# Four of the eight scaled tiles of the first norm, moved from VectorE to GpSimd in a two-block float32 kernel on one Trainium2 core

## The chip, the cores and the metric

One core of one Trainium2 chip runs the whole kernel. The metric is the device time of one launch in microseconds (us). Its engines are named as the profile names them: PE (TensorE), DVE (VectorE), ACT (ScalarE), POOL (GpSimd) and SP, whose queue issues most of the transfers.

## The reference, cut to what matters

Two model blocks follow one another on a latent of 512 tokens by 1024 channels, with a context of 256 tokens. Only the entry of the first block is touched:

```python
def rms_norm(x, g):
    xf = x.astype(jnp.float32)
    y = xf * lax.rsqrt(jnp.mean(xf * xf, axis=-1, keepdims=True) + EPS)
    return (y * g.astype(jnp.float32)).astype(x.dtype)

def modulate(h, shift, scale):
    return h * (1 + scale) + shift

hx = modulate(rms_norm(x, g_pre_mix[layer]), sh_m, sc_m)
hc = modulate(rms_norm(ctx, g_pre_mix[layer]), csh_m, csc_m)
... = project(hx, w_in[layer], ...)      # and of hc
```

With channels on partitions, a tile of the normed latent is `X * root * a + shift`: `root` is the same for all channels of a token, and `a = (1 + scale) * g` and `shift` are one number per channel.

## The kernel before, in words

Every engine has its own program, written out by hand in the order in which it runs, and semaphores tie the programs together. The latent lies channels first as eight tiles of 128 channels by 512 tokens (`X[:, kt, :]`, kt 0 to 7), the context as eight tiles of 128 by 256 (`Xc`). All float32 products of the big layers are made as three float32r products: weights and inputs are each split into a high part (a rounded copy, by ACT) and a low part (the rest, by DVE).

The part around the change is the start of the program, some 60 us:

- SP loads constants, the modulation weights (`mfirst`, `wraw`), `X`, `Xc` and the first units of `w_in`.
- DVE makes ten rows of the modulation in 20 passes (`first_modulations`, L1925, a multiply and sum of two 128x1024 tiles), then the gains (`a_mix`, `a_ctx`, signalled by `m_gain`), then the first four scaled tiles (`scaled(0, X, "a_mix", (0, 1, 2, 3))`), then the last four passes, then the sum that gives the shift columns (L1979, signalled by `m_cols`), then the low part of the first `w_in` unit (`split_lo`, L628).
- ACT squares the tiles of `X` (L1248), PE sums them over channels with a matrix of ones (`squares_total`, L724), ACT makes the root `rstd` from the sum (L1276, L1278, signalled by `n_rs`). The same follows for the context, between them the high part of `w_in` unit 0 (`split_hi`, L621).
- A scaled tile is one DVE instruction of the helper `stt` (L1869): `X[kt] * a * rstd` into one of the four buffers of `tb`, counted by `n_t`. ACT adds the shift and rounds it into the high part of `H` (`high`, L1253, which waits with `wait_tile`, counted by `n_hi`). DVE then makes the low part, `(tile + shift) - high`, into `H` (`low`, L1869, counted by `n_h`). `lows` does that for several tiles and, after each but the first, calls `scaled` for tile kt + 3, since its buffer is free by then. After five lows DVE makes the low part of `w_in` unit 1, and then the lows 5 to 7.
- PE multiplies unit 0 by the tiles of `H` as they come, three products for each tile (L638, 15 products for tiles 0 to 4, then nine for 5 to 7), then unit 1 (24 products), then both units with the context (48 products).

ACT runs `high` for tiles 0 to 3, then `split_hi` of unit 1, then the root of the context (L1293, L1295), then `high` for tiles 4 to 7. POOL has nothing to do before the first rotary swap at 111 us. After PE's start on `H` the rest of the 22 `w_in` units, attention, retention and the feed-forward layers follow.

Of the kernel before, what the change touches and what calls it, by code (L numbers as in the profile page):

```python
# [20 lines left out]
F32 = mybir.dt.float32  # L21
F32R = mybir.dt.float32r
ALU = mybir.AluOpType
ACT = mybir.ActivationFunctionType

P = 128
D = 1024
KT = D // P
L = 512
# [93 lines left out]
def build(nc, xT, ctxT, cols, mats, w, rope, rdist, crow, mod_x, mod_w, mod_c, posT, fw, fwout, decay, fwd4, inv, out):  # L123
    def sb(name, at, shape, dt=F32):
        return nc.alloc_sbuf_tensor_at(name, shape, dt, offset=BASE + at)

    with ExitStack() as stack:
        BASE = (nc.sbuf_base + 63) // 64 * 64
        K = 1024
# [13 lines left out]
        X = sb("X", o_x, [P, KT, L])  # L143
# [8 lines left out]
        o_r = o_h + 32 * K  # L152
# [3 lines left out]
        rstd = sb("rstd", o_t + 4 * K, [P, L])  # L156
        rstdc = sb("rstdc", o_t + 16 * K, [P, LC])
        accc = sb("accc", o_t + 17 * K, [P, LC])
        tb = sb("tb", o_t + 6 * K, [P, 4, L])
        acc = sb("acc", o_t + 14 * K, [P, L])  # L160
        rtmp = sb("rtmp", o_t + 18 * K, [P, L])

        posb = sb("posb", o_r + 58 * K, [2 * BANDS + 1, L])
        fwb = sb("fwb", o_r + 60 * K, [HYF, 3, HYF])
        fa = sb("fa", o_r + 61 * K, [HYF, L])
# [85 lines left out]
        def der(name, i=0, n=1):  # L251
            return dert[:, DER[name] + i:DER[name] + i + n]

        def sem(name):
            return stack.enter_context(nc.semaphore(name))
# [4 lines left out]
        s_x = sem("s_x")  # L260
# [27 lines left out]
        n_sq, n_acc, n_ss, n_rt = sem("n_sq"), sem("n_acc"), sem("n_ss"), sem("n_rt")  # L288
        n_rs, n_hi, n_h, n_x = sem("n_rs"), sem("n_hi"), sem("n_h"), sem("n_x")
        n_t = sem("n_t")  # L290
        n_fin = sem("n_fin")
        n_y = sem("n_y")
        m_cols = sem("m_cols")
        m_gain = sem("m_gain")
# [121 lines left out]

        def wait_tile(eng, k, kt):

            eng.wait_ge(n_t, KT * k + kt + 1)

        def acc_of(k):

# [801 lines left out]
        def _(act):  # L1224
            own = Own(act, s_act)
            SC = nc.scalar
# [23 lines left out]
            def high(k, kt, dst, shift, n=L):  # L1250

                wait_tile(act, k, kt)
                SC.activation(dst, tb[:, (k * KT + kt) % 4, 0:n], ACT.Identity, bias=shift).then_inc(n_hi, 1)  # L1253

            def mod_col(chunk, kt, which=0):

# [63 lines left out]
            for n in range(22):  # L1320
# [40 lines left out]
                elif n in (16, 17):  # L1361
                    act.wait_ge(s_rd, 16)
                    for t in range(NPAIR):
                        d = n - 16
                        ins = SC.activation(qd[:, d, t, :], rd[:, 2 + d, :], ACT.Exp, scale=der("lg_p", 4 * d + t))
# [76 lines left out]
            for e in range(2):  # L1442
                _, other = head_rows(e)
                SC.activation(K2[other, e, :], KA[other, :], ACT.Identity, scale=0.0,
                              bias=colt[other, COL["sel"]:COL["sel"] + 1]).then_inc(a_kh, 1)
# [260 lines left out]
            def half_highs(first, last):  # L1706

                for i in range(first, last):
                    act.wait_ge(n_t, 6 * KT + i + 1)
                    SC.activation(H[:, 0, i % KT, half_of(i)], tb[:, i % 4, 0:HL], ACT.Identity,  # L1710
                                  bias=mod2_col(3, i % KT)).then_inc(n_hi, 1)

# [75 lines left out]
        @block.gpsimd  # L1788
        def _(pool):
            own = Own(pool, s_pool)  # L1790
            PL = nc.gpsimd

            def sums(k, n=L, kts=range(KT)):

                for kt in kts:
                    if kt == KT - 1 and k in LAST_ON_PE:
                        continue
                    q = k * KT + kt
                    pool.wait_ge(n_sq, q + 1)
                    if kt == 0:  # L1800
                        if k > 2:
                            pool.wait_ge(n_ss, totals(k - 1))
                        PL.tensor_copy(acc_of(k), sqb[:, q % 2, 0:n]).then_inc(n_acc, 1)  # L1803
                    else:
                        pool.wait_ge(n_acc, acc_base(k) + kt)
                        PL.tensor_tensor(acc_of(k), acc_of(k), sqb[:, q % 2, 0:n], ALU.add).then_inc(n_acc, 1)  # L1806

            def half_swap(n):

                pool.wait_ge(q_ev, n + 1)  # L1810
                if rope_count(n) >= 2:
                    pool.wait_ge(q_done, rope_count(n) - 1)
                if n == NQR + 1:
                    pool.wait_ge(r_qd, 2)
                for block in range(4):
                    to, of = block * HALF, (block ^ 1) * HALF
                    ins = pool.dma_start(moved_tile(n)[to:to + HALF, :], RU[of:of + HALF, n % 2, 0:L])  # L1817
                    ins.then_inc(q_mv[n % 2], 16)

            for n in range(NV, NG):  # L1820
                half_swap(n)
            pool.wait_ge(w_done, ORD["w_in"] + 10)
            PL.memset(S[:, 0, 0, :, :], 0.0).then_inc(s_zero, 1)
            PL.memset(S[:, 1, 3, :, :], 0.0).then_inc(s_zero, 1)
            pool.wait_ge(s_rd, 16)
            pool.wait_ge(m_arg, 1)
            for h in range(8):
                PL.tensor_scalar(Dm[:, h, :], rd[:, 0, :], der("lg_f", h), None, ALU.mult)
                own(PL.tensor_scalar(dtmp[:, :], rd[:, 1, :], der("lg_b", h), None, ALU.mult))
                ins = PL.tensor_tensor(Dm[:, h, :], Dm[:, h, :], dtmp[:, :], ALU.add)  # L1830
                if h < 7:
                    own(ins)
            ins.then_inc(r_u, 1)
            half_swap(NQA)
            half_swap(NQA + 1)
            pool.wait_ge(r_e, 1)
            PL.tensor_tensor(Dm[:, :, :], Dm[:, :, :], ident[:, :].unsqueeze(1).to_broadcast([P, 8, P]),
                             ALU.add).then_inc(r_dm, 1)
            for n in range(NQA + 2, NQR + 2):
                half_swap(n)  # L1840
            for t in range(NPAIR):
                if t == 0:
                    pool.wait_ge(w_done, ORD["w_in"] + 22)
                elif t == 1:
                    pool.wait_ge(r_pv, 8)
                else:
                    pool.wait_ge(a_st, 12 * (t - 1))
                for e in range(2):
                    _, other = head_rows(e)
                    if t or e:  # L1850
                        pool.wait_ge(a_zero, 2 * t + e)
                    else:
                        pool.wait_ge(r_dm, 1)
                    PL.memset(q_low(t, e)[other, :].bitcast(F32), 0.0).then_inc(a_zero, 1)
            pool.wait_ge(a_zero, 8)
            sums(2)
            sums(4)

            sums(6, kts=range(6))
            sums(7)  # L1860
# [3 lines left out]
        def _(dve):  # L1864
# [3 lines left out]
            def stt(o, a, s, b, op0=ALU.mult, op1=ALU.add):  # L1868
                return VE.scalar_tensor_tensor(out=o, in0=a, scalar=s, in1=b, op0=op0, op1=op1)  # L1869
# [11 lines left out]
            def low(k, c, kt, h, shift, n=L):  # L1881

                dve.wait_ge(n_hi, c + 1)
                stt(h[:, 1, kt, :], tb[:, kt % 4, 0:n], shift, h[:, 0, kt, :].bitcast(F32), ALU.add,
                    ALU.subtract).then_inc(n_h, 1)

            def lows(k, c0, h, shift, src, gain, kts=range(KT), n=L):

                for kt in kts:
                    low(k, c0 + kt, kt, h, shift(kt), n)  # L1890
                    if kt:
                        scaled(k, src, gain, [kt + 3], n)

            def first_early(k, src, gain, use):
# [897 lines left out]
```

## Time and profile before

| what | value |
|---|---|
| time, median of 3 runs | 1436.34 us (1435.34 to 1437.79) |
| span of the profiled execution (first to last instruction) | 1433.4 us |
| PE busy | 1379.9 us, 96% |
| DVE busy | 923.8 us, 64% |
| ACT busy | 536.4 us, 37% |
| POOL busy | 93.9 us, 7% |
| mean granted clock of PE | 0.989 of full |

The profiled execution has no separate device time beside its span; what lies around the span is taken as the difference to the median of the runs, 2.9 us. Busy time is the sum over an engine's instructions; "idle before" in a timeline row is the time for which the engine stood before it, with what ended that. A line number can be that of a helper: L1869 is every `scalar_tensor_tensor` of DVE, so its rows are told apart by the tiles they write and read.

### The profile page before, as it was taken

What the parts mean: (1) busy time and instruction counts of PE and PEld (TensorE: products, weight loads), DVE (VectorE), ACT (ScalarE), POOL (GpSimd) and SP (SyncE); (2) the same over time, 40 slices, a digit from 0 to 9 for tenths busy, and PEclk for the clock granted to TensorE, in tenths of its full rate; (3) what the DMA queues carried; (4) which work ended last, traced back from release to release, by engine and by line L of the source; (5) the groups of instructions that cost most, each with busy time, mean ns of one, the idle gap of its engine ahead of it and who ended that gap; (6) DMA issues with size and microseconds to landing.
All of it is one profiled execution on the core that took longest, in us unless ns stands there. A gap on an engine that the chain in (4) does not pass through costs nothing.

```text
span 1433.4 us, 16730 instructions
## 1 busy us (share of the span) xinstructions
PE 1379.9 (96%) x6174; PEld 1090.4 (76%) x6174; DVE 923.8 (64%) x1245; ACT 536.4 (37%) x764; POOL 93.9 (7%) x110
## 2 busy tenths in 40 slices
PE   7899999999979999999999999999999999999996
PEld 5688887666748888888887477778887888888885
DVE  6855687785266666655232896999477888785222
ACT  3423353554352232232222654433454333433221
POOL 0002630000300000000110000000110000000010
PEclk9899999999989999999999999999999999999999
DMA  9424330032217666664521021220222322333211
GB/s 383 157 93 153 115 110 23 30 103 89 88 54 247 214 218 214 213 237 172 172 91 63 30 88 65 83 103 30 88 74 82 97 100 88 102 115 105 101 61 59
DMA packets 44801, 168.80 MB, mean 118 GB/s; under 512 B 5547, under 2 KB 6123, under 8 KB 43852
## 3 DMA queue, kind: packets, MB, share of 16 engines
q1 hardware_dynamic: 43340, 165.21, 33.6%
q0 software_dynamic: 1408, 2.89, 0.7%
q8 instruction: 33, 0.54, 0.2%
q14 instruction: 20, 0.16, 0.0%
HBM read 163.09 MB, written 2.10 MB: 115 GB/s over the span
## 4 chain that ended last, share of the span: by engine, by line
PE 84%; DVE 10%; ACT 2%; SPq 2%; issue 1%; DMA 1%; DVEq 0%; ACTq 0%
PE PS L638 68%; PE PS L931 2%; DVE wsp L628 1%; PE PS L1107 1%; DVE tb L1869 1%; DMA wraw<-w_w_in 1%; PE PS L1204 1%; PE PS L1175 1%; PE PS L724 1%; DVE H L1869 1%; PE PS L652 1%; PE PS L896 1%; SPq L516 1%; DVE ca L1869 1%; PE PS L995 1%
## 5 line engine op out<-in xcount | busy, mean ns | idle before, releaser
L638 PE MATMUL PS<-H,wsp 128*128 128x512 f32 x3408 | 786.5, 391 | 12.2 <-DVE wsp L628 8.8
L638 PEld LDWEIGHTS PS<-H,wsp 128*128 128x128 f32 x3408 | 635.9, 188 | 156.5 <-issue 12.0
L628 DVE TENSOR_TENSOR wsp<-wraw,wsp 128x1024 fp32r<-128x1024 f32 (+1 forms) x180 | 233.0, 1295 | 374.8 <-ACT wsp L621 374.1
L621 ACT ACTIVATE wsp<-wraw 128x1024 fp32r<-128x1024 f32 (+1 forms) x180 | 200.5, 1115 | 507.3 <-PE PS L638 494.4
L638 PE MATMUL PS<-hid,wsp 128*128 128x512 f32 x1056 | 240.0, 389 | 0.0
L638 PEld LDWEIGHTS PS<-hid,wsp 128*128 128x128 f32 x1056 | 198.1, 188 | 41.8 <-issue 0.6
L1869 DVE SCALAR_TENSOR_TENSOR cva<-PS,dert,cva 128x441 f32<-128x441 f32 (+2 forms) x176 | 122.2, 695 | 5.5
L2071 DVE CUSTOM_DVE_ANT_0 sink<-mring,crow_t,colt 128x1024 bf16<-128x1024 f32 x56 | 71.7, 1280 | 0.4
L1803 POOL COPY acc<-sqb 128x512 f32<-128x512 f32 x4 | 4.4, 1093 | 867.5 <-ACT sqb L1248 306.9
L1806 POOL TENSOR_TENSOR acc<-acc,sqb 128x512 f32<-128x512 f32 x23 | 40.8, 1773 | 193.7 <-ACT sqb L1781 82.6
L1524 ACT ACTIVATE hid<-hv 128x512 f32 (+1 forms) x22 | 13.9, 632 | 71.3 <-DVE hv L2299 71.3
L2152 DVE TENSOR_REDUCE dert<-PS 128x1 f32<-128x768 f32 x32 | 29.9, 951 | 9.3 <-PE PS L897 9.2
L1760 ACT ACTIVATE sl<-cva,colt 128x512 f32<-128x512 f32 x22 | 15.9, 725 | 50.5 <-DVE cva L1869 50.5
L724 PE MATMUL PS<-sqb,ones 128*128 128x512 f32 (+1 forms) x48 | 26.7, 719 | 7.9 <-ACT sqb L1248 7.9
L1817 POOL DMA_DIRECT2D RS<-RU x44 | 21.8, 502 | 171.9 <-ACT RU L1347 135.5
L1869 DVE SCALAR_TENSOR_TENSOR ca<-cb__148,colt,ca 128x512 f32<-128x512 f32 x40 | 30.0, 749 | 1.2 <-ACT ca L1606 0.5
L638 PEld LDWEIGHTS PS<-Hc,wsp 128*128 128x128 f32 x240 | 30.0, 192 | 0.7
L638 PE MATMUL PS<-Hc,wsp 128*128 128x256 f32 x240 | 30.2, 283 | 0.0
L652 PE MATMUL PS<-H,wsp 128*128 128x512 f32 x96 | 25.7, 429 | 4.1 <-DVE H L1869 4.1
L1869 DVE SCALAR_TENSOR_TENSOR H<-tb,dert,H 128x512 fp32r<-128x512 f32 (+1 forms) x40 | 24.7, 640 | 6.6 <-ACT H L1710 4.1
L1204 PE MATMUL PS<-invt,KS 128*128 128x256 f32 x128 | 28.1, 380 | 0.7 <-DVE KS L2474 0.7
L1248 ACT ACTIVATE sqb<-X 128x512 f32<-128x512 f32 x30 | 18.7, 627 | 26.6 <-DMA X<-xT 9.2
(307 smaller groups left out, 1361.4 us busy)
## 6 DMA issues: line engine op xcount, KB each, us to landing
mring<-mod_c SPq DMA_DIRECT2D x56, 512.0 KB, 4.7
wraw<-w_ffn_in SPq DMA_DIRECT2D x44, 512.0 KB, 3.6
wraw<-w_up SPq DMA_DIRECT2D x44, 512.0 KB, 3.4
wraw<-w_hy_in SPq DMA_DIRECT2D x24, 512.0 KB, 3.4
wraw<-w_w_in SPq DMA_DIRECT2D x22, 512.0 KB, 3.6
wraw<-w_ffn_out SPq DMA_DIRECT2D x16, 704.0 KB, 4.0
wraw<-w_down SPq DMA_DIRECT2D x16, 704.0 KB, 4.1
mfirst<-mod_x SPq DMA_DIRECT2D x12, 512.0 KB, 16.4
```

The source lines that it names most:

```text
L621: nc.scalar.activation(split_parts(name, i, r)[0], wraw[:, g % RAW, 0:n], ACT.Copy).then_inc(w_hi, 1)
L628: nc.vector.tensor_tensor(part_lo, wraw[:, g % RAW, 0:n], part_hi.bitcast(F32), ALU.subtract).then_inc(w_lo, 1)
L638: mm = nc.tensor.matmul(psum, wsp[:, o % 2, a, wk * P:(wk + 1) * P], h[:, b, kt, :], start=first and kt == kts[0] and (a, b) == (0, 0), st ...
L652: mm = nc.tensor.matmul(psums[u], wsp[:, (o + u) % 2, a, kt * P:(kt + 1) * P], h[:, b, kt, :], start=kt == 0 and (a, b) == (0, 0), stop=kt ...
L724: nc.tensor.matmul(PS[:, bank, 0:n], ones[:, :], sqb[:, q % 2, 0:n], start=kt == 0, stop=kt == KT - 1).then_inc(n_acc, 1)
L931: nc.tensor.matmul(out_bank(h), V[:, kt, h % 2 * HD:h % 2 * HD + P], p_tile(v), start=kt == 0, stop=kt == 5).then_inc(a_pv, 1)
L1204: mm = nc.tensor.matmul(PS[:, inverse_bank(j), par * 256:(par + 1) * 256], spectrum(j // 4, f, a)[:, (j % 4) * P:(j % 4 + 1) * P], invt[:, ...
L1806: PL.tensor_tensor(acc_of(k), acc_of(k), sqb[:, q % 2, 0:n], ALU.add).then_inc(n_acc, 1)
L1817: ins = pool.dma_start(moved_tile(n)[to:to + HALF, :], RU[of:of + HALF, n % 2, 0:L])
L1869: return VE.scalar_tensor_tensor(out=o, in0=a, scalar=s, in1=b, op0=op0, op1=op1)
L2071: VE.tensor_tensor_reduce((sink_w if m - 16 < MOD_W else sink)[:, :], unit, crow_t[:, which, :], 1.0, bias, ALU.mult, ALU.add, to).then_in ...
L2152: VE.tensor_reduce(der("mx", u), PS[:, b:b + 2, :].rearrange("p a b -> p (a b)")[:, 0:LA], mybir.AxisListType.X, ALU.max).then_inc(a_mx, 1)
```

## The change

POOL makes the scaled tiles 4 to 7 of the latent in a buffer of their own, `xpool` (four tiles of 2 KB in each partition), in two steps: four `tensor_tensor` that multiply `X[kt]` by `rstd`, and, once the gains are there, four `tensor_scalar` that multiply each by its column of `a_mix`, in place, each counted by `n_pt`. ACT's `high` and DVE's `low` of those tiles read `xpool` and wait for `n_pt`; DVE no longer makes them. Later waits on `n_t` count four less.

```diff
+        xpool = sb("xpool", o_r + 67 * K, [P, 4, L])
...
         def wait_tile(eng, k, kt):
 
-            eng.wait_ge(n_t, KT * k + kt + 1)
+            if k == 0 and kt >= 4:
+                eng.wait_ge(n_pt, kt - 3)
+            else:
+                eng.wait_ge(n_t, KT * k + kt + 1 - (4 if k else 0))
+
+        def tile_of(k, kt, n=L):
+
+            return xpool[:, kt - 4, 0:n] if k == 0 and kt >= 4 else tb[:, kt % 4, 0:n]
...
-                SC.activation(dst, tb[:, (k * KT + kt) % 4, 0:n], ACT.Identity, bias=shift).then_inc(n_hi, 1)
+                SC.activation(dst, tile_of(k, kt, n), ACT.Identity, bias=shift).then_inc(n_hi, 1)
...
+            pool.wait_ge(s_x, 32)
+            pool.wait_ge(n_rs, 1)
+            for kt in range(4, KT):
+                ins = PL.tensor_tensor(xpool[:, kt - 4, :], X[:, kt, :], rstd[:, :], ALU.mult)
+            own(ins)
+            pool.wait_ge(m_gain, 1)
+            for kt in range(4, KT):
+                PL.tensor_scalar(xpool[:, kt - 4, :], xpool[:, kt - 4, :], der("a_mix", kt), None,
+                                 ALU.mult).then_inc(n_pt, 1)
 
             for n in range(NV, NG):
                 half_swap(n)
...
-                stt(h[:, 1, kt, :], tb[:, kt % 4, 0:n], shift, h[:, 0, kt, :].bitcast(F32), ALU.add,
+                stt(h[:, 1, kt, :], tile_of(k, kt, n), shift, h[:, 0, kt, :].bitcast(F32), ALU.add,
                     ALU.subtract).then_inc(n_h, 1)
...
                     low(k, c0 + kt, kt, h, shift(kt), n)
-                    if kt:
+                    if kt and k:
                         scaled(k, src, gain, [kt + 3], n)
```

The order of DVE's instructions before, from the sum of the shift columns (L1979) on; `wraw` and `wsp` are the weights and their split, `H` the normed latent, `tb` the scaled tiles, `Xc` and `rstdc` the context and its root:

```order
L1979 TENSOR_TENSOR dert<-PS,colt 128x12
L628 TENSOR_TENSOR wsp<-wraw,wsp 128x1024
L1869 SCALAR_TENSOR_TENSOR H<-tb,dert,H 128x512 x2
L1869 SCALAR_TENSOR_TENSOR tb<-X,dert,rstd 128x512
L1869 SCALAR_TENSOR_TENSOR H<-tb,dert,H 128x512
L1869 SCALAR_TENSOR_TENSOR tb<-X,dert,rstd 128x512
L1869 SCALAR_TENSOR_TENSOR H<-tb,dert,H 128x512
L1869 SCALAR_TENSOR_TENSOR tb<-X,dert,rstd 128x512
L1869 SCALAR_TENSOR_TENSOR H<-tb,dert,H 128x512
L1869 SCALAR_TENSOR_TENSOR tb<-X,dert,rstd 128x512
L628 TENSOR_TENSOR wsp<-wraw,wsp 128x1024
L1869 SCALAR_TENSOR_TENSOR H<-tb,dert,H 128x512 x3
L1869 SCALAR_TENSOR_TENSOR tb<-Xc,dert,rstdc 128x256 x4
```

And in the changed kernel, where L1998, L637 and L1888 are the same lines 19 or 9 further down:

```order
L1998 TENSOR_TENSOR dert<-PS,colt 128x12
L637 TENSOR_TENSOR wsp<-wraw,wsp 128x1024
L1888 SCALAR_TENSOR_TENSOR H<-tb,dert,H 128x512 x4
L1888 SCALAR_TENSOR_TENSOR H<-xpool,dert,H 128x512
L637 TENSOR_TENSOR wsp<-wraw,wsp 128x1024
L1888 SCALAR_TENSOR_TENSOR H<-xpool,dert,H 128x512 x3
L1888 SCALAR_TENSOR_TENSOR tb<-Xc,dert,rstdc 128x256 x4
```

The four instructions that write `tb` from `X` between the lows are gone; the lows stand back to back, with the low part of unit 1 still behind the fifth.

The start of POOL's program before (`RS` and `RU` are the tiles of the rotary swap):

```order
L2781 MEMSET const-uint8-127 128x1
L1788 UNCONDITIONAL_BRANCH
L1817 DMA RS_89<-RU 32x512 x4
L1817 DMA RS_88<-RU 32x512 x4
L1817 DMA RS_89<-RU 32x512 x4
L1817 DMA RS_88<-RU 32x512 x4
L1817 DMA RS_89<-RU 32x512 x4
L1823 MEMSET S 128x512
```

And in the changed kernel:

```order
L2800 MEMSET const-uint8-127 128x1
L1797 UNCONDITIONAL_BRANCH
L1832 ISA
L1832 TENSOR_TENSOR xpool<-X,rstd 128x512 x4
L1836 TENSOR_SCALAR xpool<-xpool,dert 128x512 x4
L1826 DMA RS_90<-RU 32x512 x4
L1826 DMA RS_89<-RU 32x512 x4
L1826 DMA RS_90<-RU 32x512 x4
L1826 DMA RS_89<-RU 32x512 x4
```

The eight new instructions stand ahead of the first swap, behind the waits on `X` and on the root; the `ISA` row is POOL's configuration, which stood ahead of its first multiplication (L1828) before.

## Rows read from the trace of the kernel before

**Rows 1.** The page: busy time by engine; shares of the chain that ended last.

```profile
PE 1379.9 (96%) x6174; PEld 1090.4 (76%) x6174; DVE 923.8 (64%) x1245; ACT 536.4 (37%) x764; POOL 93.9 (7%) x110
...
PE 84%; DVE 10%; ACT 2%; SPq 2%; issue 1%; DMA 1%; DVEq 0%; ACTq 0%
```

**Rows 2.** Timeline of PE, 20 to 61 us (start us, us, engine, line, operation).

```profile
20.20 9.10 PE L724 MATMUL PS<-sqb,ones 128*128 128x512 f32 x16 [0.39 <-ACT sqb L1248]
...
45.66 1.63 PE L638 MATMUL PS<-H,wsp 128*128 128x512 f32 x6 [0.86 <-DVE H L1869]
...
52.66 7.80 PE L638 MATMUL PS<-H,wsp 128*128 128x512 f32 x33 [1.50 <-DVE H L1869]
60.30 5.92 PE L638 MATMUL PS<-Hc,wsp 128*128 128x256 f32 x48
```

**Rows 3.** Timeline of DVE, 30 to 54 us, same columns.

```profile
30.34 1.28 DVE L1925 CUSTOM_DVE_ANT_0 sink<-mfirst,crow_t,colt 128x1024 bf16<-128x1024 f32 x1
...
31.78 1.28 DVE L1925 CUSTOM_DVE_ANT_0 sink<-mfirst,crow_t,colt 128x1024 bf16<-128x1024 f32 x1
...
33.11 1.28 DVE L1925 CUSTOM_DVE_ANT_0 sink<-mfirst,crow_t,colt 128x1024 bf16<-128x1024 f32 x1
...
34.84 2.74 DVE L1869 SCALAR_TENSOR_TENSOR tb<-X,dert,rstd 128x512 f32<-128x512 f32 x4
...
42.91 0.17 DVE L1979 TENSOR_TENSOR dert<-PS,colt 128x12 f32<-128x12 f32 x1
43.00 1.22 DVE L628 TENSOR_TENSOR wsp<-wraw,wsp 128x1024 fp32r<-128x1024 f32 x1
44.76 1.41 DVE L1869 SCALAR_TENSOR_TENSOR H<-tb,dert,H 128x512 fp32r<-128x512 f32 x2 [0.55 <-ACT H L1253]
...
49.41 0.74 DVE L1869 SCALAR_TENSOR_TENSOR H<-tb,dert,H 128x512 fp32r<-128x512 f32 x1
...
50.73 1.21 DVE L628 TENSOR_TENSOR wsp<-wraw,wsp 128x1024 fp32r<-128x1024 f32 x1
51.87 2.07 DVE L1869 SCALAR_TENSOR_TENSOR H<-tb,dert,H 128x512 fp32r<-128x512 f32 x3
```

**Rows 4.** Timeline of ACT, 30 to 51 us, same columns.

```profile
30.06 0.63 ACT L1278 ACTIVATE rstd<-rtmp 128x512 f32<-128x512 f32 x1
...
43.63 0.42 ACT L1248 ACTIVATE sqb<-Xc 128x256 f32<-128x256 f32 x1 [0.44 <-PE PS L724]
43.95 2.55 ACT L1253 ACTIVATE H<-tb,dert 128x512 fp32r<-128x512 f32 x4
...
48.16 2.08 ACT L1253 ACTIVATE H<-tb,dert 128x512 fp32r<-128x512 f32 x3
```

**Rows 5.** Timeline of POOL at 1040 us, and DVE beside it.

```profile
1040.07 3.98 POOL L1806 TENSOR_TENSOR acc<-acc,sqb 128x512 f32<-128x512 f32 x2 [3.70 <-ACT sqb L1248]
...
1040.97 1.93 DVE L628 TENSOR_TENSOR upw<-wraw,upw 128x1024 fp32r<-128x1024 f32 x1 [0.31 <-ACT upw L621]
```

**Rows 6.** Line L2549: durations min/median/max in ns, first and last start.

```profile
L2549 DVE TENSOR_TENSOR X<-X,hyt x4: 412/422/1516, 1042.8 to 1052.1; 128x256 f32<-128x256 f32 x4
```

**Rows 7.** POOL alone: one 128x512 sum at 1350 us; line L1828 as Rows 6.

```profile
1350.05 1.29 POOL L1806 TENSOR_TENSOR acc<-acc,sqb 128x512 f32<-128x512 f32 x1 [13.65 <-ACT sqb L1781]
...
L1828 POOL TENSOR_SCALAR Dm<-rd,dert x8: 602/604/1452, 149.3 to 168.1; 128x128 f32<-128x128 f32 x8
```

**Rows 8.** Timeline of POOL and of DVE at 156 to 158 us.

```profile
156.34 1.40 POOL L1829 TENSOR_SCALAR dtmp<-rd,dert 128x128 f32<-128x128 f32 x1
...
157.19 1.40 DVE L2071 CUSTOM_DVE_ANT_0 sink_w<-mwin,crow_t,colt 128x1024 bf16<-128x1024 f32 x1
```

**Rows 9.** Windows: us, busy by engine, PEclk (granted clock), DMA share, GB/s.

```profile
33.00:34.00 1.00, 1.00 (x9) 1.00 (x10) 0.96 (x3) 0.00 (x0) 0.00 (x0) 0.85 1.00 370
...
43.00:44.00 1.00, 1.00 (x4) 0.50 (x2) 1.00 (x2) 0.56 (x3) 0.00 (x0) 0.53 1.02 410
...
45.00:52.60 7.60, 4.52 (x15) 2.50 (x15) 7.60 (x12) 5.90 (x10) 0.00 (x0) 1.00 0.23 71
```

More of the change, by code:

```diff
@@ L290, in build @@
         n_t = sem("n_t")
+        n_pt = sem("n_pt")
         n_fin = sem("n_fin")
@@ L1708, in half_highs @@
                 for i in range(first, last):
-                    act.wait_ge(n_t, 6 * KT + i + 1)
+                    act.wait_ge(n_t, 6 * KT + i + 1 - 4)
                     SC.activation(H[:, 0, i % KT, half_of(i)], tb[:, i % 4, 0:HL], ACT.Identity,
```

## The prediction

> **What bounds the kernel now.** I read the page first: PE is busy for 96% of the span, and 84% of the chain that ended last is PE's own work [rows 1]. So only time that PE stands or runs half empty can be won or lost. POOL, the engine that gets new work, is busy for 7% and has nothing at all to do before 111 us; busy shares alone would call the change free.
>
> Next I read PE's timeline at the start [rows 2]. PE takes the first tiles of `H` from 45.66 us on and stands before each group until DVE has made the next low part. The last wait ends at 52.66, on `H` tile 5. From there PE has work without a gap: 33 products in 7.80 us, the context's from 60.30 on, and so through all of `w_in`. What is behind 52.66 depends only on it: weights are fetched ahead, as their buffers come free, and those waits move with it. **So the question is when PE can start those 33 products**, and each us there is a us of the whole.
>
> The timelines of DVE and ACT [rows 3, 4] show who sets 52.66. DVE works back to back from 30.34 to 44.2: passes of the modulation, 1.28 us each with 0.05 to 0.16 us between them, the first four scaled tiles in 2.74 us, four more passes, the column sum at 42.91 (done 43.08), the low weights 43.00 to 44.22. It stands 0.55 us for ACT's first high part, and then alternates lows and scaled tiles. ACT could begin its highs at 43.95 only, since its last square ends at 44.05. So DVE's chain up to the column sum has about 0.85 us to spare towards ACT, and 0.55 us towards the first low.
>
> **What the change removes.** Four scaled tiles leave DVE between 46.09 and 50.73, with start to start distances of 0.66 us (49.41 to the next instruction; 50.73 less 49.41 is a low and a scaled tile, 1.32 us) [rows 3]: 4 x 0.66 = 2.65 us. Not all of it counts. Low 4 needs ACT's high 4, and ACT comes to high 4 at 48.16, behind the weights and the context's root [rows 4]; of 2.08 us for three, one takes 0.7, so high 4 is done at 48.85. Low 4 then starts at 48.9 rather than 49.41, which saves 0.5, and the scaled tile between it and the weights of unit 1 saves 0.66. **Gain: 1.17 us**, if nothing ahead moves. The two removed ahead of that are hidden behind ACT.
>
> **What it adds on POOL.** Four `tensor_tensor` of 128x512. Alone, such a sum takes 1.29 us [rows 7]. Four `tensor_scalar` of 128x512, which the trace doesn't have; of 128x128 it takes 0.60 alone [rows 7]. POOL starts when the root is there, 30.69 [rows 4]. Alone it would be through by about 40 and even with waits by 44, and ACT wants tile 4 at 48. POOL's own duration is hidden with room to spare, and so is its queue: the swap behind it waits until 111 us.
>
> **What POOL does to DVE.** This is the term that decides. At 1040 us two POOL sums of 128x512 take 3.98 us rather than 2.58, and the DVE instruction beside them 1.93 us [rows 5], where the same shape takes 1.22 [rows 3]. The next one, 128x256 with two inputs in SBUF, takes 1516 ns against a median of 422 [rows 6]: 1.09 us more, although it was queued right behind its forerunner. So the two engines take turns, and a POOL sum of this size that finds DVE busy puts up to 1.09 us on it. The 128x128 `tensor_scalar` at 156.34 took 1.40 for 0.60, waiting for DVE, and the modulation pass beside it 1.40 for 1.28 [rows 8]: 0.12 us on DVE. That pass is the very instruction that POOL will now meet at 31 us.
>
> The Trainium skill (SBUF — State Buffer, "Who interferes with whom") says that a DVE instruction with two SBUF inputs and a GpSimd instruction that reads SBUF exclude each other for the whole instruction, whoever comes first. That they take turns, the trace shows with its 1.09 us. That the hold lasts the whole instruction it does not show: 0.12 us of a 0.60 us instruction. By the page the sum would be larger (rival 3).
>
> The sum on DVE, turn by turn: POOL's first product waits until the pass of 30.34 ends (31.62) and holds 1.09; the pass of 31.78 had a gap of 0.16 ahead of it, so it loses 0.93. The second holds back the pass of 33.11 (gap 0.05): 1.04. The third comes before the gains: 1.04. The fourth falls on the first scaled tile: 1.0. Together 4.0 us. For the `tensor_scalar` I take four times the 0.12 of a quarter of its size, 0.48, less about 0.1 for the gaps it can use: 4 x 0.38 = 1.5 us. Its bounds are 0 (all in gaps) and the whole instruction, 0.60 and three times 0.12 more, 0.96 each; the value is the one nearest to a measured row of the same operation. **Delay of DVE's column sum: d = 5.5 us**, bounds 3.3 (sums that lose a turn now and then) and 7.8. There is no other idle time on DVE between 30.7 and 44.2 in which it could vanish.
>
> **The sum.** Column sum done 43.08 + 5.5 = 48.58. ACT's highs start at 48.63, not 43.95: 4.68 later, and all that follows on ACT in fixed order too, so high 4 starts at 52.84 and is done at 53.5. DVE's lows 0 to 3 are done by 52.4 and wait for it. Low 4 to 54.25, weights of unit 1 to 55.4, low 5 to 56.1 (its 0.74), PE's 33 products from 56.16 instead of 52.66. **Net: +3.5 us**, which is d - 2.0. On the profiled execution 1433.4 + 3.5 = 1436.9, with 2.9 around it 1439.8 us; I give 1439.8 against the median of 1436.34. A measurement of this kernel can tell 0.2%, 2.9 us, from no change, so the forecast lies just beyond that line, at d over 4.9.
>
> **PE's clock.** It was granted full until the window 33 to 34, where the mean is 0.85, so it fell at about 33.7, 4.4 us after the last wide product of the sums of squares (20.20 + 9.10 = 29.30); it came back near 43.9 after some 4 us of the context's sums, and was full from 45 on [rows 2, 9]. Now PE will stand from 44.8 to about 50.6, 5.8 us, so it probably falls to 1.2 GHz around 49. The first 15 products, at 0.24 us each when full (7.80 over 33) and 0.47 at half, then fill the wait for tile 5: some 9 of them by 54.7, the other 6 in 1.4 us, 56.1. That just fits, and I take nothing; if the clock came back 4 us later, 4 us of half speed would cost 2 more, and never within the 48 products about 9.
>
> **The rivals.**
>
> 1. *POOL gives way.* If DVE's back-to-back stream keeps POOL out and loses no time itself, d is under 0.6 and the gain of 1.17 stands: 1435.2 us, on the other side, not slower. For it: many POOL rows near 150 us are longer and few DVE rows are. Against it: the 1.09 us in rows 6, which came between two queued DVE instructions. It decides at d below 2.0, where the loss ends. 0.07.
> 2. *Part of it hides.* The `tensor_scalar` cost nothing, or POOL misses turns: d between 2 and 4.9, net 0 to +2.9, middle 1438.2. It asks that POOL's own latency between instructions puts its reads beside the read of the accumulator and the small gains. 0.29.
> 3. *The whole instruction is held.* 1.29 less 0.1 four times and 0.96 less 0.1 four times, d = 8.2, net +6.2: 1442.5 us. That is what the page's rule gives. Against it are the 0.12 us of rows 8. 0.06.
> 4. *The clock stays low* under the first products of `H` and adds 2 to 4 us to the forecast: 1443. For it: the long stand of PE. Against: it rose after 4 us of sparser work. 0.10.
> 5. *The change doesn't relieve DVE,* because tile 4 comes from POOL later than ACT asks (52.8 in the forecast, done by 44): only if POOL is kept out until DVE first idles. Then the loss is about that of the forecast. 0.02.
>
> The forecast itself, d from 4.9 to 6.5, has 0.46.
>
> **How the numbers follow.** Slower by over 0.2%: forecast, rivals 3 and 4 and 5, 0.46 + 0.06 + 0.10 + 0.02 = 0.64, less 0.04 for runs that scatter by 1 us: 0.60. Within: rival 2 and most of 1, with those 0.04: 0.38. Faster by over 0.2% would need 2.9 us, more than the 2.65 that is removed at all: 0.02. The time is the forecast's, 1439.8. Range: from 1436.8 (half of rival 2 and rival 1 below it, some 0.15) to 1442.8 (below rival 4's middle): 0.8.
>
> **What the profile would show.** Right: DVE's passes of L1925 from 31 to 38 us at about 2.3 us instead of 1.28 for two of them; POOL's four sums at 1.8 to 2.4 us; the column sum near 48.6; ACT's highs right behind it; low 4 with an idle time that ACT ended; PE's 33 products from 56.2; from there all distances as before. Wrong: passes at 1.28 throughout, the column sum at 43, and the 33 products at 51.5; or a granted clock of 0.5 behind 56 us. A loss that appears later than 61 us would be of something I haven't seen.

## The result, and the profile after

| | before | changed |
|---|---|---|
| median of 12 runs each on the same chip | 1436.48 us | 1440.2 us |
| span of the profiled execution | 1433.4 us | 1439.2 us |
| time against before | | 1.0023, 95% interval 1.0015 to 1.0032 |

The changed kernel is 3.3 us slower (0.0023 of 1436.5; 2.2 to 4.6 by the interval). The forecast was 3.5 us, 1439.8 us, with a range of 1436.8 to 1442.8. (The two medians alone lie 3.7 us apart, inside that interval.)

The page of the changed kernel, its busy line and its chain, against [rows 1]:

```profile
PE 1383.4 (96%) x6174; PEld 1093.9 (76%) x6174; DVE 925.6 (64%) x1241; ACT 536.0 (37%) x764; POOL 108.7 (8%) x118
...
PE 84%; DVE 11%; ACT 2%; issue 1%; DMA 1%; SPq 0%; DVEq 0%; ACTq 0%
```

POOL is busy 14.8 us more, and 3.5 us are added to PE's busy time although it does the same work, which says that part of it ran at a lower clock. The chain has DVE at 11% instead of 10.

DVE's timeline, against [rows 3]. The columns are start, duration, engine, line and operation; L1944 is L1925 of before, L1888 is L1869, L1998 is L1979, L637 is L628:

```profile
31.27 1.28 DVE L1944 CUSTOM_DVE_ANT_0 sink<-mfirst,crow_t,colt 128x1024 bf16<-128x1024 f32 x1
...
32.71 2.06 DVE L1944 CUSTOM_DVE_ANT_0 sink<-mfirst,crow_t,colt 128x1024 bf16<-128x1024 f32 x1
...
34.81 2.16 DVE L1944 CUSTOM_DVE_ANT_0 sink<-mfirst,crow_t,colt 128x1024 bf16<-128x1024 f32 x1
...
37.01 2.33 DVE L1888 SCALAR_TENSOR_TENSOR dert<-dert,colt 128x8 f32<-128x8 f32 x2
39.38 3.61 DVE L1888 SCALAR_TENSOR_TENSOR tb<-X,dert,rstd 128x512 f32<-128x512 f32 x4
42.91 1.27 DVE L1944 CUSTOM_DVE_ANT_0 sink<-mfirst,crow_t,colt 128x1024 bf16<-128x1024 f32 x1
...
44.23 1.59 DVE L1944 CUSTOM_DVE_ANT_0 sink<-mfirst,crow_t,colt 128x1024 bf16<-128x1024 f32 x1
...
45.97 1.48 DVE L1944 CUSTOM_DVE_ANT_0 sink<-mfirst,crow_t,colt 128x1024 bf16<-128x1024 f32 x1
...
48.82 0.17 DVE L1998 TENSOR_TENSOR dert<-PS,colt 128x12 f32<-128x12 f32 x1
...
53.98 0.75 DVE L1888 SCALAR_TENSOR_TENSOR H<-xpool,dert,H 128x512 fp32r<-128x512 f32 x1 [1.21 <-ACT H L1262]
...
55.79 2.07 DVE L1888 SCALAR_TENSOR_TENSOR H<-xpool,dert,H 128x512 fp32r<-128x512 f32 x3
```

The pass of 31.27 is the last one ahead of POOL's work, and takes 1.28 us. Then POOL begins, and until it is through the rows of DVE are longer than before, but for the pass of 42.91: 0.78 and 0.88 us on two passes, 1.96 on the pair of gains (2.33; it took 0.37), 0.87 on the four scaled tiles (3.61, 2.74 before), 0.31 and 0.20 on two more passes. **That is 5.0 us, all of it inside the rows of DVE instructions**, none of it shown as idle. The column sum comes at 48.82. Of its 5.91 us against before, 0.93 are of this execution's start: the pass that stands at 31.78 in the kernel before stands at 32.71 here, ahead of any new work; the rest is 4.98.

POOL's timeline:

```profile
32.38 6.95 POOL L1832 TENSOR_TENSOR xpool<-X,rstd 128x512 f32<-128x512 f32 x4 [31.93 <-ACT rstd L1287]
39.53 7.72 POOL L1836 TENSOR_SCALAR xpool<-xpool,dert 128x512 f32<-128x512 f32 x4 [0.21 <-DVE dert L1888]
```

Four sums in 6.95 us, four products in 7.72; Four such sums would take 5.2 us at the 1.29 us of one alone [rows 7], so POOL lost 1.8 us on them, half of what DVE lost. What the products would take alone no run shows. POOL is through at 47.3, six us before ACT asks for the first tile.

ACT and PE, against [rows 4] and [rows 2]:

```profile
49.02 2.56 ACT L1262 ACTIVATE H<-tb,dert 128x512 fp32r<-128x512 f32 x4 [4.52 <-DVE dert L1998]
...
53.24 2.54 ACT L1262 ACTIVATE H<-xpool,dert 128x512 fp32r<-128x512 f32 x4
```

```profile
50.93 13.79 PE L647 MATMUL PS<-H,wsp 128*128 128x512 f32 x48 [5.15 <-DVE H L1888]
64.56 5.67 PE L647 MATMUL PS<-Hc,wsp 128*128 128x256 f32 x46
```

ACT's highs start 5.07 us late, high 4 at 53.24, and low 4 waits for it with 1.21 us of idle time on DVE (the row at 53.98). PE takes its first product 5.27 us late, and the context's 4.26 us late (64.56, before 60.30). From there on to 362 us every distance is as before. The profiled execution then loses another 1.6 us at 367, in a way that kernels without POOL's tiles show too (last section).

PE's clock, windows of the changed kernel (us, busy us and number of PE, weight loads, DVE, ACT, POOL; granted clock; DMA share and GB/s):

```profile
54.00:56.00 2.00, 2.00 (x6) 1.58 (x5) 2.00 (x3) 1.79 (x3) 0.00 (x0) 0.50 0.00 0
56.00:60.00 4.00, 4.00 (x17) 3.24 (x17) 3.96 (x9) 1.71 (x4) 0.00 (x0) 0.93 0.37 131
```

PE took its first products, from 50.93 on, at half the clock, and the full clock came back at about 56.5 us. Low 5 starts at 55.79; the context's products start 8.77 us behind it, where it was 8.43 before (60.30 less 51.87). So the clock cost 0.34 us.

### The profile page after: what moved, and what is told of

Same layout as the page of the kernel before. It is cut to its first block, busy times and chain, and to the rows that moved or that the text cites. A ratio compares the mean times of both kernels' runs of the same rounds, so it can differ in the third digit from the quotient of the medians.

```text
span 1439.2 us, 16736 instructions
## 1 busy us (share of the span) xinstructions
PE 1383.4 (96%) x6174; PEld 1093.9 (76%) x6174; DVE 925.6 (64%) x1241; ACT 536.0 (37%) x764; POOL 108.7 (8%) x118
## 4 chain that ended last, share of the span: by engine, by line
PE 84%; DVE 11%; ACT 2%; issue 1%; DMA 1%; SPq 0%; DVEq 0%; ACTq 0%
PE PS L647 68%; PE PS L940 2%; DVE wsp L637 1%; DVE sink L1944 1%; PE PS L1116 1%; DVE tb L1888 1%; DMA mfirst<-mod_x 1%; PE PS L1213 1%; PE PS L1184 1%; PE PS L661 1%; PE PS L905 1%; DVE ca L1888 1%; PE PS L1004 1%; PE PS L906 1%; PE PS L733 1%
## 5 line engine op out<-in xcount | busy, mean ns | idle before, releaser
L637 DVE TENSOR_TENSOR wsp<-wraw,wsp 128x1024 fp32r<-128x1024 f32 (+1 forms) x180 | 232.9, 1295 | 377.1 <-ACT wsp L630 376.4
L1888 DVE SCALAR_TENSOR_TENSOR cva<-PS,dert,cva 128x441 f32<-128x441 f32 (+2 forms) x176 | 122.2, 694 | 5.5
L1888 DVE SCALAR_TENSOR_TENSOR ca<-cb__149,colt,ca 128x512 f32<-128x512 f32 x40 | 30.0, 749 | 1.2 <-ACT ca L1615 0.5
L733 PEld LDWEIGHTS PS<-sqb,ones 128*128 128x128 f32 x48 | 11.3, 267 | 22.6 <-ACT sqb L1257 13.8
```

Of the source, the lines that this page charges most:

```text
L637: nc.vector.tensor_tensor(part_lo, wraw[:, g % RAW, 0:n], part_hi.bitcast(F32), ALU.subtract).then_inc(w_lo, 1)
L733: nc.tensor.matmul(PS[:, bank, 0:n], ones[:, :], sqb[:, q % 2, 0:n], start=kt == 0, stop=kt == KT - 1).then_inc(n_acc, 1)
```

## The experiments

Each run's time is a ratio to the kernel before on the same chip, and the last column is that ratio in us of some 1436.

| run | ratio | 95% interval | in us |
|---|---|---|---|
| changed kernel | 1.0023 | 1.0015 to 1.0032 | +3.3 |
| e1, POOL's work beside an unchanged DVE | 1.0043 | 1.0029 to 1.0056 | +6.2 |
| e2, the relief alone | 0.9989 | 0.9980 to 0.9998 | -1.6 |
| e3, POOL only writes | 0.9994 | 0.9985 to 1.0003 | -0.9 |
| e4, POOL reads one tile, not two | 1.0003 | 0.9994 to 1.0012 | +0.4 |
| e5, high 4 first | 1.0024 | 1.0014 to 1.0033 | +3.5 |
| e6, e5 with PE kept warm | 1.0016 | 1.0006 to 1.0025 | +2.3 |
| v1, eight modulation rows on PE | 1.0046 | 1.0026 to 1.0067 | +6.6 |
| v3, the same in the changed kernel | 1.0037 | 1.0026 to 1.0048 | +5.3 |
| v2, latent ahead of the context | 1.0037 | 1.0024 to 1.0050 | +5.3 |
| w1, units 0 and 1 interleaved | 0.9989 | 0.9980 to 0.9998 | -1.6 |
| w2, the same with POOL's tiles | 1.0022 | 1.0013 to 1.0031 | +3.2 |
| w3, w1 with the context interleaved | 1.0002 | 0.9993 to 1.0012 | +0.3 |

**The theory** (A): POOL and DVE take turns at reading SBUF, so that each POOL instruction lengthens a DVE instruction ahead of the column sum. The rival (B): the work on POOL is free, and the loss comes from the new waits, from the buffer, or from PE's clock.

### e1: POOL's work beside an unchanged DVE

```diff
-            if k == 0 and kt >= 4:
-                eng.wait_ge(n_pt, kt - 3)
-            else:
-                eng.wait_ge(n_t, KT * k + kt + 1 - (4 if k else 0))
+            eng.wait_ge(n_t, KT * k + kt + 1)
...
-            return xpool[:, kt - 4, 0:n] if k == 0 and kt >= 4 else tb[:, kt % 4, 0:n]
+            return tb[:, kt % 4, 0:n]
...
-                    if kt and k:
+                    if kt:
```

(and two waits on `n_pt` ahead of the next writes to that memory, which nobody felt)

> GpSimd's eight instructions stay, but nobody reads what they make: VectorE makes all eight scaled tiles as in the kernel before. Theory A (turns on reads of SBUF): VectorE's column sum of the modulation (the instruction 128x12) comes 5.0 us late relative to its passes, as in the changed kernel, and the 1.17 us of relief are missing: about 4.4 us slower than before, some 1.2 more than the changed kernel. Theory B (GpSimd's work is free and the loss of the changed kernel comes from its new waits and buffers, or from TensorE's clock): no slower than before.

DVE's and PE's timelines of e1:

```profile
31.63 2.05 DVE L1942 CUSTOM_DVE_ANT_0 sink<-mfirst,crow_t,colt 128x1024 bf16<-128x1024 f32 x1
...
47.72 0.17 DVE L1996 TENSOR_TENSOR dert<-PS,colt 128x12 f32<-128x12 f32 x1
...
56.84 7.79 PE L644 MATMUL PS<-H,wsp 128*128 128x512 f32 x33 [1.24 <-DVE H L1886]
```

The pass at 31.63 takes 2.05 us, the column sum comes at 47.72, and the 33 products start 4.18 us later than before, 4.33 if the earlier start of that pass (31.63, before 31.78) is counted; 4.4 was expected. By the timed runs e1 is 6.2 us slower, 4.2 at the low end of its interval. Either way the loss is there without any of the new waits and without a reader of `xpool`: B's first two causes are out. The third, PE's clock, can't be what lengthens the rows of DVE; what it adds behind them is in e5 and e6.

### e2 and e3: the relief without POOL, and with a POOL that only writes

e2:

```diff
-                eng.wait_ge(n_pt, kt - 3)
+                eng.wait_ge(n_t, 4)
...
-            return xpool[:, kt - 4, 0:n] if k == 0 and kt >= 4 else tb[:, kt % 4, 0:n]
+            return X[:, kt, 0:n] if k == 0 and kt >= 4 else tb[:, kt % 4, 0:n]
```

and POOL's block taken out. 

> GpSimd's eight instructions are gone and VectorE doesn't make the four tiles either: the scaling of tiles 4 to 7 is left out (ScalarE and VectorE read X itself). Both theories of the relief: 1.2 us faster than before, no more, since the fifth low part then waits for ScalarE's high part, with an idle time in front of it; without that wait it would be 2.65. The first matmul behind tile 5 at about 51.5 us if the start is as in the profile of before.

ACT's and PE's timelines of e2:

```profile
44.23 2.56 ACT L1262 ACTIVATE H<-tb,dert 128x512 fp32r<-128x512 f32 x4 [0.18 <-DVE dert L1989]
...
51.79 7.78 PE L647 MATMUL PS<-H,wsp 128*128 128x512 f32 x33 [0.83 <-DVE H L1879]
```

e3:

```diff
-                ins = PL.tensor_tensor(xpool[:, kt - 4, :], X[:, kt, :], rstd[:, :], ALU.mult)
+                ins = PL.memset(xpool[:, kt - 4, :], 1.0)
...
-                PL.tensor_scalar(xpool[:, kt - 4, :], xpool[:, kt - 4, :], der("a_mix", kt), None,
-                                 ALU.mult).then_inc(n_pt, 1)
+                PL.memset(xpool[:, kt - 4, :], 1.0).then_inc(n_pt, 1)
```

> As the changed kernel, but GpSimd's eight instructions are memsets of the same tiles, which read nothing; tiles 4 to 7 are constants, the scaling is left out. Theory A: VectorE's passes stay at 1.28 us, the column sum is on time, and the kernel is 1.2 us faster than before. Theory B (buffers and waits): 3 us slower, as the changed kernel. If writes exclude too: in between, with up to 0.45 us on each of eight VectorE instructions.

POOL's, DVE's and PE's timelines of e3:

```profile
31.64 1.91 POOL L1832 MEMSET xpool<- 128x512 f32 x4 [31.19 <-ACT rstd L1287]
...
31.79 1.28 DVE L1943 CUSTOM_DVE_ANT_0 sink<-mfirst,crow_t,colt 128x1024 bf16<-128x1024 f32 x1
...
33.11 1.28 DVE L1943 CUSTOM_DVE_ANT_0 sink<-mfirst,crow_t,colt 128x1024 bf16<-128x1024 f32 x1
...
42.92 0.17 DVE L1997 TENSOR_TENSOR dert<-PS,colt 128x12 f32<-128x12 f32 x1
...
48.37 0.75 DVE L1887 SCALAR_TENSOR_TENSOR H<-xpool,dert,H 128x512 fp32r<-128x512 f32 x1 [1.41 <-ACT H L1262]
...
50.98 7.84 PE L647 MATMUL PS<-H,wsp 128*128 128x512 f32 x33 [0.83 <-DVE H L1887]
```

Beside the memsets the passes take 1.28 us, and the column sum comes at 42.92, where it was 42.91. The waits and the buffer of the change are all there, and the kernel is not slower (-0.9 us, interval -2.2 to +0.4). ACT's highs start at 43.42 here and the 33 products at 50.98, 7.56 behind them; before it was 8.71. In e2 the highs start at 44.23 and the products at 51.79, 7.56 again. **So the relief is 1.15 us between the first high and the products**, and low 4 waits for ACT (1.41 us, the row of 48.37), as the prediction had it. Of both runs 1.2 us less than before was expected; e2's 1.6 us (0.3 to 2.9) agree, and e3's 0.9 does within its interval.

The cause is that POOL reads. The Trainium skill (SBUF — State Buffer, "Who interferes with whom") says that a DVE instruction with two SBUF inputs contends with a GpSimd instruction that reads SBUF and not with one that only writes it; e3 agrees, with 1.28 us beside the memsets, where the changed kernel has 2.06 beside the sums.

### e4: one tile read instead of two

```diff
-                ins = PL.tensor_tensor(xpool[:, kt - 4, :], X[:, kt, :], rstd[:, :], ALU.mult)
+                ins = PL.tensor_scalar(xpool[:, kt - 4, :], X[:, kt, :], col("eps"), None, ALU.mult)
```

> As the changed kernel, but the four products with the root become four products with a column (one tile read rather than two); the root is left out of tiles 4 to 7. Theory A with a hold in proportion to what is read: VectorE loses about 0.35 us to each of eight instructions, 2.8 in all instead of 5.0, and the kernel is about 0.8 us slower than before. Whole-instruction hold: 0.9 us each, 7 in all, 5 us slower.

DVE's and PE's timelines of e4:

```profile
31.87 1.48 DVE L1944 CUSTOM_DVE_ANT_0 sink<-mfirst,crow_t,colt 128x1024 bf16<-128x1024 f32 x1
...
33.39 1.58 DVE L1944 CUSTOM_DVE_ANT_0 sink<-mfirst,crow_t,colt 128x1024 bf16<-128x1024 f32 x1
...
35.78 3.60 DVE L1888 SCALAR_TENSOR_TENSOR tb<-X,dert,rstd 128x512 f32<-128x512 f32 x4
...
45.52 0.17 DVE L1998 TENSOR_TENSOR dert<-PS,colt 128x12 f32<-128x12 f32 x1
...
53.29 7.79 PE L647 MATMUL PS<-H,wsp 128*128 128x512 f32 x33 [0.38 <-DVE H L1888]
```

The pass takes 1.48 and 1.58 us, not 2.06 and 2.16. Added over DVE's rows the loss is 2.5 us (0.20, 0.30, 0.36, 0.86, 0.30, 0.20, 0.31), so eight such instructions cost 0.32 us each; the sums of the changed kernel cost 0.9 each (3.6 for four). The kernel is 0.4 us slower than before, where 0.8 was expected and 5 by a hold of the whole instruction. That last is out for this kernel: the product that costs DVE 0.32 us takes 0.60 alone even at a quarter of the size [rows 7], and the sum that costs it 0.9 takes 1.29 alone.

### e5 and e6: is it ACT, and what does PE's clock do?

e5 is the changed kernel with `high` for tiles 0 to 4 ahead of `split_hi(act, "w_in", 1)`, and for 5 to 7 behind the context's root:

```diff
-            for kt in range(4):
+            for kt in range(5):
                 high(0, kt, H[:, 0, kt, :], mod_col(0, kt))
             split_hi(act, "w_in", 1)
...
-            for kt in range(4, KT):
+            for kt in range(5, KT):
                 high(0, kt, H[:, 0, kt, :], mod_col(0, kt))
```

> The changed kernel, with ScalarE's high part of tile 4 moved ahead of its split of w_in unit 1 and the context's root. Theory A with ScalarE as the bound behind the column sum: the idle time before the fifth low part (1.21 us in the changed kernel's profile) goes, the fifth follows the fourth, and the kernel is about 1.2 us faster than the changed kernel, 2.1 slower than before. If VectorE's delay alone counted: no difference to the changed kernel.

DVE's and PE's timelines of e5, and windows (columns as above):

```profile
51.94 0.75 DVE L1888 SCALAR_TENSOR_TENSOR H<-xpool,dert,H 128x512 fp32r<-128x512 f32 x1
...
53.85 2.08 DVE L1888 SCALAR_TENSOR_TENSOR H<-xpool,dert,H 128x512 fp32r<-128x512 f32 x3
...
50.18 13.63 PE L647 MATMUL PS<-H,wsp 128*128 128x512 f32 x48 [4.91 <-DVE H L1888]
63.66 5.92 PE L647 MATMUL PS<-Hc,wsp 128*128 128x256 f32 x48
...
50.00:52.00 2.00, 1.82 (x4) 1.49 (x5) 2.00 (x5) 2.00 (x4) 0.00 (x0) 0.50 0.75 233
52.00:54.00 2.00, 2.00 (x6) 1.58 (x5) 1.97 (x4) 1.97 (x5) 0.00 (x0) 0.50 0.07 29
54.00:56.00 2.00, 2.00 (x7) 1.53 (x7) 2.00 (x4) 1.05 (x2) 0.00 (x0) 0.63 0.46 172
```

The idle time in front of low 4 is gone, and low 5 starts 5.57 us behind ACT's first high (48.28), where the changed kernel has 6.77. Yet the time is the same, and the context's products start 15.38 us behind the first high, where it was 15.54. PE explains it: the granted clock is 0.5 from 50 to 54 us and 0.63 in the next two, so that the first 15 products were not done when tile 5 was there (its low part ends at 54.6). With the 15 done and a full clock the context's products would have started 7.6 us behind that, at 62.2; they started at 63.7.

e6 is e5 with six matmuls on PE, whose result nobody reads, in the stand:

```diff
             squares_total(1)
+            for _ in range(6):
+                nc.tensor.matmul(PS[:, 4, :], ones[:, :], X[:, 0, :], start=True, stop=True)
```

> The run with the fifth high part first, and six matmuls of 128x512 on TensorE behind the context's sums of squares, whose result nobody reads, so that TensorE doesn't stand from 45 to 50 us. Theory of the clock (the fall to 1.2 GHz behind that stand took back what the earlier fifth low part gave): the granted clock is full from 50 us on, the 33 products start behind low part 5 and the kernel is about 1.3 us faster than without them, some 2.1 slower than before. Otherwise: no difference, 3.5 slower than before.

PE's timeline and windows of e6:

```profile
50.96 3.94 PE L647 MATMUL PS<-H,wsp 128*128 128x512 f32 x15
55.45 7.83 PE L647 MATMUL PS<-H,wsp 128*128 128x512 f32 x33 [0.55 <-DVE H L1890]
63.11 5.92 PE L647 MATMUL PS<-Hc,wsp 128*128 128x256 f32 x48
...
50.00:52.00 2.00, 2.00 (x8) 1.14 (x7) 2.00 (x4) 2.00 (x4) 0.00 (x0) 1.00 0.40 82
```

The clock is full, the 15 products take 3.94 us and PE waits for tile 5 again. From the first high (49.05 here) to the context's products it is 14.06 us, 1.32 less than in e5. By the timed runs e6 gains 1.2 us on e5, though the intervals overlap. So **behind the delay of DVE stood a second bound, the clock**, which had cost the changed kernel only 0.3 us (8.77 less 8.43), since the wait for ACT covered the rest.

### v1, v3, v2: shorten DVE's stream instead

v1 and v3 set `MOD_ON_PE = 8` and drop rows 6 and 7 from `MOD_ROWS`, in the kernel before and in the changed one.

> The kernel before with modulation rows 6 and 7 made by TensorE (eight rows there, not six), so that VectorE has four passes of 1.28 us less ahead of the column sum. If the 0.85 us of slack towards ScalarE's squares is real, this gains nothing, or little: the first high part still starts at about 44 us, since the squares of the context end there, and TensorE's 4 us more may delay them by 0 to 1 us. Between 0 and 1 us slower than before. If VectorE's stream alone bounds: 3 us faster or more.

> The changed kernel with modulation rows 6 and 7 on TensorE: VectorE loses the same 5 us to GpSimd but has 5.4 us less to do ahead of the column sum, so the delay is covered and the relief of 1.2 us is left. Theory A: 0.2 to 1.2 us faster than before, at least 3 faster than the changed kernel. If the loss of the changed kernel came from something else than VectorE's stream ahead of the column sum (PE's clock, new waits behind it): 2 to 3 us slower than before.

PE's and ACT's timelines of v1:

```profile
30.89 12.18 PE L673 MATMUL PS<-dert,mfirst 128*128 128x2 f32 x80
...
56.95 9.25 PE L638 MATMUL PS<-H,wsp 128*128 128x512 f32 x33 [1.50 <-DVE H L1869]
...
44.17 0.42 ACT L1248 ACTIVATE sqb<-Xc 128x256 f32<-128x256 f32 x1 [4.94 <-PE PS L724]
```

Both missed. Before, PE's 48 small matmuls took 6.1 us; these 80 take 12.2, since the last ran at half the clock (in v1 20 of them in the two us from 33 at a clock of 1.00, 11 in the two from 37 at 0.50), and the context's sums stand behind them. ACT's squares wait 4.94 us for them, and the highs start at 48.23. DVE had its 5.4 us, and stood 4.4 of them for the rows that PE made. v3 has the same (highs at 51.4), so it doesn't tell whether the delay can be covered; only that PE's queue was no free place either.

v2 has, on top of v1, ACT's eight highs and PE's unit 0 ahead of the context's last six squares, and DVE's eight lows ahead of unit 1's low weights.

> The kernel before, without GpSimd's part, with eight modulation rows on TensorE and the latent ahead of the context: ScalarE makes all eight high parts right behind the split of unit 0, TensorE multiplies unit 0 before it sums the last six squares of the context. Worked out from the rows: the first low part at about 41 instead of 44.8 us, the eighth by 50.2, unit 1 from 51.4, the context's products at about 57 instead of 60.3: 3 us faster than before. It fails if the root of the context then comes so late that the context's low parts bound (their eight pairs take 6.7 us behind it): then about as before.

It missed for the same reason, the column sum waited for PE until 42.6, and for the one named: the root of the context came at 59 us, and DVE stood 4.2 us for it.

### w1, w2, w3: a better order of PE

In w1 PE interleaves units 0 and 1 of `w_in`, three tiles apart, as `pair_matmuls` does elsewhere, and DVE makes unit 1's low weights behind low 2:

```diff
-            lows(0, 0, H, lambda kt: mod_col(0, kt), X, "a_mix", range(0, 5))
+            lows(0, 0, H, lambda kt: mod_col(0, kt), X, "a_mix", range(0, 3))
             split_lo(dve, "w_in", 1)
-            lows(0, 0, H, lambda kt: mod_col(0, kt), X, "a_mix", range(5, KT))
+            lows(0, 0, H, lambda kt: mod_col(0, kt), X, "a_mix", range(3, KT))
...
+                for step in range(KT + lag):
+                    for u, kt in ((0, step), (1, step - lag)):
```

> The kernel before, without GpSimd's part; TensorE interleaves w_in units 0 and 1, unit 1 three tiles behind, and VectorE makes unit 1's low weights behind the third low part. VectorE's work is the same in sum, low part 7 still comes at 53.9, but TensorE fills its waits with unit 1 and has both units done by about 55.5. Then the context's low parts bound, until 60.6, and its second unit follows: done at 63.9 instead of 66.0, 2.1 us faster than before. If TensorE's 33 products behind low part 5 were no bound: no difference.

> The same order of TensorE and VectorE in the changed kernel. Now VectorE's own end of the context's low parts bounds both, and GpSimd's tiles take 2.65 us from VectorE's stream and put 5.0 on it: by theory A 2 to 3 us slower than the run with the pair alone, about as the kernel before. Had GpSimd's work been free, it would be the fastest of all, 4 us under before.

> As the run with the pair alone, with the two units interleaved for the context too, unit 1 four tiles behind. TensorE is done with both at about 62.4 instead of 63.9, but unit 2's weights can't be split before unit 0 is done at 61.0, so TensorE then stands for about 1 us. About 3 us faster than before, at most 1.3 more than the pair alone; if the stand is longer than that, no difference between the two.

PE's timelines of w1, w2 and w3:

```profile
50.41 9.21 PE L815 MATMUL PS<-H,wsp 128*128 128x512 f32 x39 [1.50 <-DVE H L1885]
59.45 5.92 PE L815 MATMUL PS<-Hc,wsp 128*128 128x256 f32 x48
```

```profile
51.02 12.95 PE L824 MATMUL PS<-H,wsp 128*128 128x512 f32 x48 [5.91 <-DVE H L1904]
63.80 5.92 PE L824 MATMUL PS<-Hc,wsp 128*128 128x256 f32 x48
```

```profile
59.27 5.91 PE L815 MATMUL PS<-Hc,wsp 128*128 128x256 f32 x48
65.56 0.84 PE L747 MATMUL PS<-ident,VT 128*128 128x128 f32 x6 [0.38 <-issue]
```

w1 is 1.6 us faster than before (0.3 to 2.9), where 2.1 was expected: the products of both units are through at 59.45 with a column sum at 43.94, a us later than before. From ACT's first high (44.14) to the context's products it is 15.31 us, where it was 16.35. It is the one version of these that computes the whole reference and beats both kernels. w2 differs by POOL's tiles alone and is 4.7 us slower than w1, more than the 2 to 3 expected: PE's stand before 51.02 brought the low clock again (0.50 from 50 to 54 us), and its 48 products took 12.95. w3 gains nothing on w1: PE's next work, the transposes, starts 6.29 us behind the context's first product (65.56 less 59.27), where in w1 it is 5.75. Unit 0 is done later there, ACT splits unit 2's weights only then and copies unit 0's result behind that, and the transposes need the copy (its last row ends at 65.46). That is 0.5 of the 1.9 us between the two timed runs; the intervals leave the rest open.

## Why the prediction was right

- *The bound.* PE's start on tile 5 was the place; every us there reached the end, as the unchanged distances behind 64.56 show.
- *The gain, 1.17 us.* Measured 1.15 us in e2 and e3, with the wait for ACT that it named. Removing that wait brought nothing (e5), which the prediction had not worked out.
- *The delay, d = 5.5 us.* Measured 4.98 in the changed kernel, 4.96 in e1. The sums' share was 3.6, not 4.0: two passes lost 0.78 and 0.88, not 0.93 and 1.04. With the gaps ahead of them, 0.16 and 0.05, that is a hold of 0.93 to 0.94 us for a 128x512 sum, where 1.09 was read from [rows 6]; why the rows differ is open. The products' share was 1.4, not 1.5. Their hold was 0.36 on a pass (0.31 and a gap of 0.05), so four times the 0.12 of a quarter of the size, 0.48, was too much, and the 0.1 taken off for gaps covered most of that.
- *The net, d - 2.0.* With 4.98 it gives 3.0. The trace has 4.26 at the context's products less 0.93 of the start, 3.33; the rest of 0.3 is the clock.
- *The clock.* "That just fits, and I take nothing" did not quite hold. The full clock was counted on from 54.7 us; it came at 56.5, which cost 0.34 us. That reaches into the prediction's own sign of being wrong, a clock of 0.5 behind 56 us, though far from the 2 to 4 us of rival 4. e5 shows how close it was: with tile 5 a us earlier the clock was the bound.
- *Luck.* The forecast of 3.5 is nearer to the 3.33 of the trace than its terms are: the delay was 0.5 too high, and the clock, taken as nothing, cost 0.3. That the timed runs say 3.3 too is no finer proof, since their interval goes from 2.2 to 4.6. And d of 4.98 lies just inside the forecast's branch, which begins at 4.9.
- *The rivals.* POOL giving way is excluded by the rows of DVE, the hold of the whole instruction by e4, a hidden part by the 5.0 us counted, the low clock as a further 2 to 4 us by the 0.3, POOL being late by its end at 47.3.
- *Slips in the working.* The middle of rival 2, a net of 0 to 2.9, is 1437.8 and not 1438.2. Half of rival 2 and all of rival 1 are 0.21, not some 0.15, so the range had less than 0.8 by the prediction's own chances.

What stays open: e1's timed 6.2 us is more than its trace's 4.2, though its interval reaches down to that; and no run here shows the delay covered by shorter work ahead of the column sum, since v3 put that work on a queue that was full.

## What to carry to other kernels

An engine that is idle is not a free place for work if it takes turns at reading with the engine on the critical path, as POOL and DVE did here. Look in the trace for one instruction of each beside the other, and charge the work to both: here eight POOL instructions took 5.0 us from DVE to save it 2.65. Then ask whether what is saved stands behind the work that is slowed; here it did, and only 1.15 us of the saving counted. When a wait ahead of PE goes, look at the granted clock before counting the gain.

## What was not expected of the hardware

PE's granted clock fell after a short stand in one execution and not in another. Before unit 2 of `w_out` PE stands 1.81 us in both kernels, at 362.5 before and 366.8 after. Windows of the changed kernel's trace there:

```profile
362.00:366.00 4.00, 2.96 (x14) 2.10 (x12) 0.51 (x1) 1.60 (x3) 0.00 (x0) 1.00 0.00 0
366.70:370.00 3.30, 3.23 (x8) 2.53 (x9) 1.24 (x2) 1.65 (x3) 2.31 (x2) 0.57 0.61 173
370.00:375.00 5.00, 5.00 (x22) 4.12 (x21) 0.00 (x0) 0.77 (x1) 0.00 (x0) 0.94 0.28 96
```

The clock was full before the stand, 0.57 behind it and 0.94 in the next 5 us; 144 products took 34.54 us, where the kernel before took 32.96 at a full clock. That is 1.6 of the 5.8 us between the two spans. It is not the change: the profiled executions of all 14 kernels have the stand of 1.81 us there. Four took 34.5 to 34.6 us for these products: the changed kernel and v3, but also v2 and w1, in which POOL makes no tiles. The other ten took 33.0, with e1, e5, e6 and w2, in which it does, among them. What decides between the two is open, and it is a reason not to read a change from one pair of spans. v1 shows the like at 56.95 us, where 33 products took 9.25 us behind a stand of 1.5, with a granted clock of 0.50 from 57 to 59, and the kernel before 7.80 behind the same stand.

A memset on POOL, 128x512, neither slowed DVE nor was slowed by it: all eight took 0.52 to 0.53 us (e3), while a product of one tile took at least 1.65 us in the changed kernel and a sum up to 2.25.
